# Another table of expert capacities in the MoE stage of a decoder layer

**Profile.** How to read it: one execution, slowest core, us unless ns; L and a number is a source line. 1 busy time by engine, 2 the same in 40 slices (tenths; PEclk the granted TensorE clock), 3 DMA queues, 4 the chain that set the end, 5 groups by cost and what they waited for, 6 DMA issues and landing times. The chain is left out here.

```text
span 1733.2 us, 27675 instructions
## 1 busy us (share of the span) xinstructions
PE 1625.1 (94%) x11350; PEld 1158.1 (67%) x11350; DVE 756.3 (44%) x1395; ACT 630.3 (36%) x1195; POOL 121.9 (7%) x216
## 2 busy tenths in 40 slices
PE   6999988999999999999999999969999999999984
PEld 3889777888888889999999989743333333333331
DVE  3524446888888764454455464750000000000006
ACT  4535435666655553343534353311111111111112
POOL 0000011111111000000000030000000000000000
PEclk9999989999999999999999999989999999999997
DMA  9464561111111275374447564379999999999877
GB/s 371 164 201 137 169 211 36 53 53 52 42 53 53 87 275 191 130 267 126 167 140 254 177 202 148 114 315 426 423 424 394 424 427 426 411 426 398 372 300 301
DMA packets 97156, 404.62 MB, mean 233 GB/s; under 512 B 12503, under 2 KB 40439, under 8 KB 84088
## 3 DMA queue, kind: packets, MB, share of 16 engines
q1 hardware_dynamic: 84768, 380.23, 57.7%
q0 software_dynamic: 7248, 17.71, 2.6%
q10 hardware_dynamic: 5016, 4.93, 0.9%
HBM read 365.29 MB, written 44.84 MB: 237 GB/s over the span
## 5 line engine op out<-in xcount | busy, mean ns | idle before, releaser
L1149 ACT ACTIVATE wup<-wraw 128x1024 fp32r<-128x1024 f32 x120 | 126.7, 1059 | 269.8 <-PE ps L1948 231.5
L1609 DVE TENSOR_TENSOR wlow<-wraw,wup 128x1024 fp32r<-128x1024 f32 x120 | 146.7, 1223 | 158.3 <-ACT wup L1149 157.8
L1948 PE MATMUL ps<-wg,xT 128*32 128x512 f32 (+2 forms) x1200 | 163.4, 608 | 4.7 <-DMA wg<-w_gate 3.6
L1948 PE MATMUL ps<-wd,aT 128*32 128x512 f32 (+2 forms) x1200 | 157.2, 599 | 7.1 <-DMA wd<-w_down 5.7
L1948 PE MATMUL ps<-wu,xT 128*32 128x512 f32 (+2 forms) x1200 | 155.6, 594 | 0.5 <-DMA wu<-w_up 0.4
L1948 PE MATMUL ps<-h_up,wup 128*128 128x384 f32 (+1 forms) x384 | 125.8, 328 | 3.2 <-DVE wlow L1609 3.2
L1948 PE MATMUL ps<-h_low,wup 128*128 128x384 f32 (+1 forms) x384 | 124.8, 325 | 0.0
L1948 PE MATMUL ps<-h_up,wlow 128*128 128x384 f32 (+1 forms) x384 | 124.7, 325 | 0.0
L1948 PEld LDWEIGHTS ps<-wd,aT 128*32 128x32 f32 (+2 forms) x1200 | 48.5, 115 | 112.0 <-issue 110.2
L1948 PEld LDWEIGHTS ps<-wg,xT 128*32 128x32 f32 (+2 forms) x1200 | 46.4, 116 | 101.8 <-issue 99.3
L1948 PEld LDWEIGHTS ps<-wu,xT 128*32 128x32 f32 (+2 forms) x1200 | 47.0, 114 | 93.3 <-issue 91.3
(11 more groups left out here) (392 smaller groups left out, 3276.3 us busy)
## 6 DMA issues: line engine op xcount, KB each, us to landing
wg<-w_gate SPq DMA_DIRECT2D x32, 2048.0 KB, 13.9
wu<-w_up SPq DMA_DIRECT2D x32, 2048.0 KB, 15.1
wd<-w_down SPq DMA_DIRECT2D x32, 2048.0 KB, 15.2
wraw<-w_ga SPq DMA_DIRECT2D x24, 512.0 KB, 3.6
wraw<-w_gr SPq DMA_DIRECT2D x24, 512.0 KB, 3.6
wraw<-w_at SPq DMA_DIRECT2D x24, 512.0 KB, 3.5
wraw<-w_lr SPq DMA_DIRECT2D x24, 512.0 KB, 3.5
wraw<-w_out SPq DMA_DIRECT2D x24, 512.0 KB, 3.6
```

Of the source, the lines that this page charges most:

```text
L1149: act.activation(wup[n % UP][:, :, :], wraw[n % RAW][:, :, :], ACT.Copy).then_inc(w_rounded, 1)
L1609: V.tensor_tensor(wlow[n % RAW][:, :, :], wraw[n % RAW][:, :, :], wup[n % UP][:, :, :].bitcast(F32), ALU.subtract).then_inc(w_split, 1)
L1948: return pe.matmul(out, lhsT, rhs, start=start, stop=stop, skip_group_check=True)
```

**Starting point.**

| what | before |
|---|---|
| median of 3 runs | 1737.53 us (1735.2 to 1738.14) |
| the profiled execution: its time, its span | 1735.2 us, 1733.2 us |
| TensorE busy in the span | 1625.1 us (94%) |
| granted TensorE clock, mean | 0.974 |
| expert matmuls on TensorE: gate, up, down, x1200 each | 163.4, 155.6, 157.2 us |
| DMA over the span | 404.62 MB, mean 233 GB/s |

**Reference program.**

```python
D_MODEL = 1024; N_GROUPS = 4; EXPERTS_PER_GROUP = 8; N_EXPERTS = 32; TOP_K = 2; D_EXPERT = 512
...
    g_star = jnp.argmax(g_logits, axis=-1).astype(jnp.int32)
    in_group = jnp.take_along_axis(e_logits, g_star[:, None, None], axis=1)[:, 0]
    top_v, top_i = lax.top_k(in_group, TOP_K)
    gate_w = jax.nn.softmax(top_v, axis=-1) * jnp.take_along_axis(p_group, g_star[:, None], axis=1)
    e_idx = g_star[:, None] * EXPERTS_PER_GROUP + top_i.astype(jnp.int32)
...
    def expert_block(args):
        xblk, e = args
        g = xblk @ w_gate[e]
        u = xblk @ w_up[e]
        return (jax.nn.silu(g) * u) @ w_down[e]
```

**Patch.** The tuple CAPS is another one; all else that depends on it is worked out from it when the kernel is built.

```diff
-CAPS = (3, 3, 3, 3, 3, 2, 2, 2, 6, 2, 2, 4, 2, 3, 2, 3, 3, 2, 3, 2, 4, 2, 2, 2, 6, 2, 2, 3, 2, 2, 2, 4)
+CAPS = (5, 3, 4, 2, 2, 2, 3, 3, 2, 6, 2, 2, 3, 3, 3, 3, 2, 3, 3, 2, 6, 2, 2, 2, 2, 4, 2, 2, 4, 2, 2, 4)
```

**Outcome.** Change in run time: +0.66%.

| | before | after |
|---|---|---|
| median | 1737.42 us (4 runs) | 1748.34 us (4 runs) |
| ratio to before, 95% interval | | 1.0066 [1.0046, 1.0088] |
| profiled execution: time, span | 1735.2 us, 1733.2 us | 1752.67 us, 1750.8 us |
| expert matmuls for each of gate, up, down | x1200 | x784 |

The account below looks back on a forecast made before the run. The prediction took TensorE and the weight DMA to be close to level in the MoE stage, with rounds on TensorE setting the end. It summed 22.6 + 1.8 - 12 = +12 us to 1750 us, range 1743 to 1761 us.

Parts of the forecast that it names:

- One round more, 22.6 us: MoE stage: the change adds one round, all on the path that sets the end, +22.6 us.
- 1.8 us for more rounds of two groups: MoE rounds: six more have two groups and six have one, each priced 0.3 us longer, +1.8 us.
- Fewer, larger groups save nothing: TensorE in MoE rounds: groups of a round run beside each other on the array, so fewer, larger ones save nothing.
- The strongest way to no loss: MoE stage: more than 15.5 us of waits all go, one-group rounds run shorter; about 1737 us; chance of the same 0.05.
- No block of overflow goes away: Last block of the MoE stage: its loop ran only once before, so the change takes no overflow block away.
- Some 12 us of waits come back: TensorE's waits for weights in three MoE stretches: 15.5 us lost, some three quarters expected back, 12 us.

**Why the prediction was right in its time and wrong in two of its reasons.**

The time was forecast at 1750 us, within 1743 to 1761 us, and slower; it came out at 1748.34 us, 1.0066 [1.0046, 1.0088] of before. The main cause is the 22nd round: it adds 23.35 us of TensorE time to a chain of rounds that has no gaps, as two kernels show that load only half of most weights and so never wait for one (stages of 507.49 and 530.84 us). Of this, 12.4 us come back: beside those same two kernels the stage lost 16.3 us before and 3.95 us after. 15.2 us of the one and 3.8 us of the other lie in the rounds with a wait for weights, so 11.3 us of what came back are those waits; the other 1.0 us lies in the first gate product, which ran at a lower clock in the profile of before, ahead of any such wait. The stage measured 10.98 us longer (23.35 - 16.32 + 3.95). Point by point:

- **One round more, 22.6 us: right. And 1.8 us for more rounds of two groups: too much, and for a wrong reason.** Together 24.4 us were forecast; 23.35 us were measured, one round of 22.64 us and 0.7 us more. The prediction read 22.94 us as what a round of two groups takes. But in the stretch that it read, the up and down products have four groups and only the gate products two. Where all three have two groups, the changed kernel takes 22.56 us from one start to the next, less than the 22.64 us of four groups throughout; the 22.94 us stand where two and four groups alternate. Without waits, in the two kernels with half loads, the rounds take 22.75 us on average with the table of before (19 rounds, 1173.17 to 1605.47 us) and 22.77 us with the new one (20 rounds, 1169.47 to 1624.81 us), so the other table costs hardly more per round.
- **Fewer, larger groups save nothing: right.** With 22 rounds, 76 groups instead of 48 took 1751.1 us against 1748.34 us, and in the traces that difference lies in the rounds with waits for weights; with 21 rounds, 50 groups instead of 74 left the time at 0.9987 [0.9973, 1.0001] of before. The Trainium skill, "TensorEngine Tiling (Array Packing)", section "Tiling Modes", says that tiles of the array execute in parallel; the traces agree: 64 matmuls of 32 columns, 32 of 64 and 16 of 128 take 7.07, 7.09 and 7.13 us.
- **The strongest way to no loss, 1737 us, if more waits went than were counted and one-group rounds ran shorter: it did not come.** One-group products take 7.13 us, no less than the others; undisturbed rounds with such products took 22.52 to 22.78 us; and even with no wait for weights left the changed kernel takes 1743.83 us (forecast for that: 1746 us).
- **No block of overflow goes away: right.** The last block's gate matrix is loaded once in both traces.
- **Some 12 us of waits come back: right in size (11.3 us), wrong in one of its two reasons.** It read 15.5 us as lost before, and 15.2 us were. That three quarters of this come back was a guess, and since one of its reasons failed, its closeness is in part luck. The reasons were these two: one round more for the same weights, and fewer experts that must be loaded within one round of their buffer's release. It also miscounted: the table before has 14 of these, not 13 as the text and the table ahead of it say; the new one has 6. The second reason failed. The 21 rounds of before in an order with only 7 such experts gained nothing that can be measured (0.9987 [0.9973, 1.0001]; TensorE idle for weights 12.7 us instead of 9.7 us), and 22 rounds with 16 of them kept most of the gain (idle 4.9 us; a stage 2.95 us longer than with 6). So the number of late experts does not set the waits; the added time of the 22nd round goes with their loss in both orders that were run.

The balance behind this can be worked out from the traces. Over the numbered rounds, before, the DMA moved 499.36 us x 414 GB/s = 206.7 MB, of which 4.2 MB are the gate and up matrices of the last block, for which no round waits. At the 426 GB/s of a full stretch of 50 us the other 202.5 MB take 475 us. TensorE without waits takes 482 us for the same rounds (kernel before with half loads, from 1162.52 us to the end of its last down product at 1637.38 + 7.09 us). With the two sums so close, unevenness in how the experts follow each other can show as a wait. That is an argument from sums, not shown by a run of its own, but the reordered 21 rounds, whose waits moved and did not shrink, fit it. After, the DMA has 510.35 us x 405 GB/s = 206.7 MB, again 475 us without the last block's, and TensorE 505 us (1158.87 to 1657.06 + 7.09 us with half loads): 30 us of slack instead of 7 us, and few waits are left. The Trainium skill, "DMA: Bandwidth & Descriptors", section "Bandwidth", gives 425 GB/s for loads of 16 MB on one core; the 425 to 429 GB/s of the full stretches agree.

Before, the rounds with waits lost 15.2 us, but TensorE sat idle for weights only 9.7 us. Of the difference 4.5 us are the clock: behind idle times of 2.39 and 3.31 us its mean grant was 0.81 and 0.56 over the next matmuls, which took 1.7 and 2.8 us longer. The rest, 1.0 us, stays unassigned. The other 1.0 us, in the first gate product, is the clock as well: with what leads up to it this product took 11.81 us at a mean grant of 0.76 in the one profile of before, and 10.65 us at 0.85, with the same four groups, with half loads. Whether it is so in every execution of the kernel before is open; it is no part of what the prediction counted.

**What to carry to other kernels.**

Where a stage streams weights behind matmuls, work out both sums before you price an added piece of TensorE work: bytes over the full-rate GB/s of the trace, and TensorE's time without waits. If they are close, part of the added time can come back, since it also gives the DMA time: here the piece cost 23.35 us, and 11.3 us of waits went. With 21 rounds another order of the same work moved the waits and removed none; with 22 rounds two orders differed by 2.95 us in the stage.

**What the runs showed of the hardware.**

The cost of a short wait is not its length alone: in the kernel before, a wait of 3.31 us was followed by 6.47 us for matmuls that take 3.65 us elsewhere, at a mean granted clock of 0.56, while matmuls behind waits of 1.95 us in that kernel and 2.09 us in the changed one ran at 1.00. In two kernels with their capacities in another order, the matmuls behind a wait of 2.23 us ran at 1.00, and those behind 2.49, 2.99 and 4.13 us at 0.68, 0.81 and 0.57.

Two groups of 64 columns are as fast as four of 32 when all products of a stretch have them (22.56 against 22.64 us for one round's length); where the two alternate, it is 22.94 us. No run separates the cause of these 0.3 us.
